# Seven buffers instead of five for the modulation rows' weights, three of their sums before the last early block, and the last convolution of u ahead of its unit's sums

**Trace summary.** One profiled execution on the slowest core, in us unless ns is written; L12 is line 12 of the kernel. 1 busy time (PEld: TensorE's weight loads), 2 busy tenths in 40 slices (PEclk: granted clock), 3 DMA queues, 4 the chain that ended last, 5 costly groups with the idle time before them and its releaser, 6 DMA issues.

```text
span 1010.7 us, 12580 instructions; the slowest of 8 cores (996.2 to 1010.7 us)
## 1 busy us (share of the span) xinstructions
PE 871.0 (86%) x4540; PEld 459.6 (45%) x4540; DVE 349.2 (35%) x484; ACT 190.7 (19%) x321; POOL 119.2 (12%) x211
## 2 busy tenths in 40 slices
PE   3588899988889796989869997999999999887764
PEld 0245566565547685466758423333333333322211
DVE  0132316987567676468767404000000000000002
ACT  0131313431121211235312001011111111100100
POOL 0000001122122222011001000022211221200000
PEclk9988899998999999999999998999999999999998
DMA  8999996979999999966799699999999999999995
GB/s 257 329 340 330 330 322 195 316 232 321 312 320 310 316 323 302 335 220 244 250 325 355 221 309 345 317 333 343 342 335 335 348 339 336 341 346 336 337 347 194
DMA packets 60247, 313.01 MB, mean 310 GB/s; under 512 B 7224, under 2 KB 7904, under 8 KB 36308
## 3 DMA queue, kind: packets, MB, share of 16 engines
q1 hardware_dynamic: 41674, 244.95, 72.0%
q0 software_dynamic: 18432, 67.12, 20.3%
q10 hardware_dynamic: 80, 0.13, 0.0%
HBM read 311.55 MB, written 0.57 MB: 309 GB/s over the span
## 4 chain that ended last, share of the span: by engine, by line
PE 40%; DMA 28%; SPq 17%; DVE 8%; issue 4%; ACT 2%; DVEq 0%; POOL 0%; POOLq 0%; ACTq 0%
SPq L593 17%; DMA dve_w<-ada 13%; PE ps L1997 11%; DMA wada<-ada 8%; PE ps L1920 4%; DMA ring<-stream 3%; DVE dve_acc L1171 3%; PE ps L1937 3%; PE ps L1904 2%; PE ps L1549 2%; DMA wv<-w_v 2%; PE ps L1540 2%; PE ps L1756 2%; DMA raw<-z_w 2%; PE ps L1798 1%
## 5 line engine op out<-in xcount | busy, mean ns | idle before, releaser
L1997 PE MATMUL ps<-ring,x 128*64 128x512 f32 x704 | 163.2, 604 | 1.8 <-DMA ring<-stream 1.8
L1171 DVE SCALAR_TENSOR_TENSOR dve_acc<-dve_w,cT_s,dve_acc 128x1024 f32<-128x1024 f32 x90 | 115.4, 1282 | 64.6 <-DMA dve_w<-ada 61.4
L2043 PE MATMUL ps<-ring,h_all 128*64 128x512 f32 x352 | 86.0, 611 | 29.5 <-DMA ring<-stream 29.5
L1997 PEld LDWEIGHTS ps<-ring,x 128*64 128x64 f32 x704 | 46.8, 137 | 98.8 <-issue 98.0
L694 POOL DMA_DIRECT2D dve_w<-ada x96 | 51.2, 533 | 339.3 <-DVE dve_acc L1171 173.6
L1500 DVE TENSOR_TENSOR res_f<-ps,gain_f 128x1024 f32<-128x1024 f32 x1 | 1.2, 1224 | 259.9 <-PE ps L2095 259.9
L1549 PE MATMUL ps<-wada,cpad 128*32 128x512 f32 x256 | 42.8, 746 | 38.5 <-DMA wada<-ada 38.5
L2043 PEld LDWEIGHTS ps<-ring,h_all 128*64 128x64 f32 x352 | 25.0, 138 | 87.3 <-issue 87.2
L1075 DVE TENSOR_TENSOR w_lo<-raw,w_hi 128x1024 fp32r<-128x1024 f32 x22 | 26.9, 1221 | 107.8 <-ACT w_hi L769 107.5
L1574 PE MATMUL ps<-hT_hi,w_hi 128*128 128x256 f32 x112 | 33.9, 303 | 26.9 <-DVE w_lo L1075 26.9
L1920 PE MATMUL ps<-ring,x 128*32 128x512 f32 x352 | 46.9, 605 | 0.0
(11 more groups left out here) (289 smaller groups left out, 1305.2 us busy)
## 6 DMA issues: line engine op xcount, KB each, us to landing
ring<-stream SPq DMA_DIRECT2D x147, 1024.0 KB, 28.9
dve_w<-ada POOLq DMA_DIRECT2D x96, 512.0 KB, 9.5
wada<-ada SPq DMA_DIRECT2D x32, 1024.0 KB, 14.7
raw<-z_w SPq DMA_DIRECT2D x54, 512.0 KB, 9.7
late_w<-ada POOLq DMA_DIRECT2D x32, 512.0 KB, 8.6
wv<-w_v SPq DMA_DIRECT2D x16, 512.0 KB, 9.5
xT_s<-xT SPq DMA_DIRECT2D x4, 1536.0 KB, 18.9
xnat_s<-xnat SPq DMA_DIRECT2D x16, 384.0 KB, 14.8
```

Of the source, the lines that this page charges most:

```text
L1171: nc.vector.scalar_tensor_tensor(acc[:], w[:], cT[:, k:k + 1], acc[:], ALU.mult, ALU.add)\
L1997: mm = nc.tensor.matmul(ps[r * OWN:(r + 1) * OWN, bank, :], x1[:, k + e, NT - OWN:], w[:, e * 512:(e + 1) * 512], start=first and e < 2, s ...
L2043: mm = nc.tensor.matmul(ps[r * OWN:(r + 1) * OWN, c, :], h_all[:, x, :], w[:, cols.start + r * step:cols.stop + r * step], start=(x == 0), ...
```

**Timings so far.**

| what | before |
|---|---|
| time, median of 3 | 1015.31 us (1013.6 to 1016.49) |
| the profiled execution: time, span | 1012.3 us, 1010.7 us (cores 996.2 to 1010.7) |
| granted TensorE clock, mean of a core | 0.961 to 0.967 of full speed |
| TensorE, VectorE, ScalarE, GpSimd busy | 86%, 35%, 19%, 12% |
| loads of the program | 311.55 MB read, 309 GB/s over the span |

**Reference program.**

```python
mod = (silu(c) @ w_ada + b_ada).reshape(6, 2048)      # shift, scale, gate, twice
h   = x * (1 + mod[1]) + mod[0]                       # latent tokens; context with mod_c
z   = h @ w_in                                        # q | kv | k_rope | u | v | o | gates
a   = attention(rms(z_q) @ w_uq, rms(z_kv) @ w_ukv, axial rotary)      # 8 heads
u   = silu(dwconv3(z_u, ml_conv_w) + ml_conv_b)       # 1024 channels, 768 tokens
m   = bidirectional_mlstm(u @ w_mq, u @ w_mk, z_v, gates)
y   = concat(a, sigmoid(z_o) * norm(m)) @ w_out
x   = LN(ALPHA * x + mod[2] * y)
g   = (x * (1 + mod[4]) + mod[3]) @ w_up
x   = LN(ALPHA * x + mod[5] * ((silu(dwconv3(g_gate)) * g_up) @ w_down))
```

**Modification.**

- ADA_SLOTS goes from 5 to 7: two more tiles dve_w, in the places that late_w0 and late_w1 have later (offsets -12 and -8). mrows, the front's turned rows, moves from offset 160 (the place of dve_acc0) to -8.
- ADA_FRONT = 3: the sums of tiles 0 to 2 stand on VectorE at the head of the eighth block of the front, before that block's w_lo, and no longer wait for the last turned rows. The numbers that the table fixes for the first units (5, 1, 1, 5, 0, 0, 3, 2, 1) stay, now of tiles 3 onward; the later u units share 74 tiles where they shared 77.
- GpSimd's load of tile 4 waits for the eighth block's turned rows, that of tile 5 for the last low part of h (tile 3 had that wait).
- The first late loads wait for the last use of the buffer whose place they take.
- In the last u unit the convolution stands before the unit's tiles, not after them.
- The semaphore kr_in is folded into mem_in.

```diff
--- before.py
+++ after.py
@@ -154,16 +154,17 @@
 
 ADA_PARTS = 8
 IN_STREAM = 6
-ADA_SLOTS = 5
+ADA_SLOTS = 7
+ADA_FRONT = 3
 DVE_ADA = {}
 _first = {EARLY1: 5, EARLY1 + 1: 1, EARLY1 + 2: 1, U1: 5, U1 + 1: 0, U1 + 2: 0, U1 + 3: 3, U1 + 4: 2, U1 + 5: 1}
 _share = {("u", 0): 5.2, ("u", 1): 4.8}
-_fixed = IN_STREAM * KT - sum(_first.values())
+_fixed = IN_STREAM * KT - ADA_FRONT - sum(_first.values())
 _weight = [_share.get((u[0], u[2]), 0.6) if n > U1 + 5 else 0.0 for n, u in enumerate(UNITS)]
 _weight = [_first.get(n, w * _fixed / sum(_weight)) for n, w in enumerate(_weight)]
-_m = 0
+_m = ADA_FRONT
 for _n in range(NU):
-    _to = round(IN_STREAM * KT * sum(_weight[:_n + 1]) / sum(_weight))
+    _to = ADA_FRONT + round((IN_STREAM * KT - ADA_FRONT) * sum(_weight[:_n + 1]) / sum(_weight))
     for _x in range(_m, _to):
         DVE_ADA.setdefault(_n, []).append(divmod(_x, KT))
     _m = _to
@@ -174,6 +175,8 @@
 LATE_FRONT = sum(LATE_TILES) + LATE_AFTER + sum(LATE_HEADS)
 assert LATE_FRONT + LATE_SUMS == LATE
 LATE_KB = [-12, -8, 36, -4, 80]
+
+LATE_IN = [1, 4, 2, 3, 0]
 
 
 def late_slots():
@@ -302,7 +305,7 @@
     stat = at("stat", [P, 64], 3.6875)
 
     wada = at("wada", [P, 4, 4, 512], 128)
-    mrows = at("mrows", [P, 2, 512], 160)
+    mrows = at("mrows", [P, 2, 512], -8)
     cpad = at("cpad", [P, KT, 32], 178)
     hT_hi = at("hT_hi", [P, KT, TOK], 4, F32R)
     hT_lo = at("hT_lo", [P, KT, TOK], 52, F32R)
@@ -336,7 +339,7 @@
     rot_own = at("rot_own_s", [ROPE, 2, NT], 192.9375)
     own = at("own_s", [P, LB, NT], 193.5)
 
-    dve_w = [at(f"dve_w{i}", [P, ADA], kb) for i, kb in enumerate((194.5625, 152, 156, 164, 168))]
+    dve_w = [at(f"dve_w{i}", [P, ADA], kb) for i, kb in enumerate((194.5625, -12, 152, 156, -8, 164, 168))]
     late_w = [at(f"late_w{i}", [P, ADA], kb) for i, kb in enumerate(LATE_KB)]
     dve_acc = [at(f"dve_acc{i}", [P, ADA], kb) for i, kb in enumerate((160, 172))]
     late_acc = [at(f"late_acc{i}", [P, ADA], kb) for i, kb in enumerate((194.5625, 181))]
@@ -428,7 +431,7 @@
     conv_begun = sem("conv_begun")
     narrow_kept, rope_raw_kept, rope_turned, rope_kept, uk_kept = (
         sem(x) for x in ("narrow_kept", "rope_raw_kept", "rope_turned", "rope_kept", "uk_kept"))
-    kr_in, kr_swapped, kr_ready = sem("kr_in"), sem("kr_swapped"), sem("kr_ready")
+    kr_swapped, kr_ready = sem("kr_swapped"), sem("kr_ready")
     own_turned, sum_ready, root_ready, normed = sem("own_turned"), sem("sum_ready"), sem("root_ready"), sem("normed")
     gate_in, biased, soft_ready, gates_ready, erow_exp = (
         sem(x) for x in ("gate_in", "biased", "soft_ready", "gates_ready", "erow_exp"))
@@ -436,7 +439,7 @@
         sem(x) for x in ("cols_turned", "cols_kept", "tok_done", "tok_kept", "arow_sent"))
     mask_in = sem("mask_in")
     dve_w_in = [sem(f"dve_w_in{s}") for s in range(ADA_SLOTS)]
-    late_in = dve_w_in[1:] + dve_w_in[:1]
+    late_in = [dve_w_in[s] for s in LATE_IN]
     dve_ada_done, pool_own = sem("dve_ada_done"), sem("pool_own")
     dve_summed, row_in, row_ready, row_sent = (sem(x) for x in ("dve_summed", "row_in", "row_ready", "row_sent"))
     dve_own = sem("dve_own")
@@ -547,8 +550,8 @@
                     fetch_row(0)
                     fetch_row(1)
                     sp.wait_ge(ada_used, 32)
-                    sp.dma_start(kr_rot[:], io["kr_rot"]).then_inc(kr_in, 16)
-                    sp.dma_start(swap[:], io["kr_rot"][:, 2 * LAT:]).then_inc(kr_in, 16)
+                    sp.dma_start(kr_rot[:], io["kr_rot"]).then_inc(mem_in, 16)
+                    sp.dma_start(swap[:], io["kr_rot"][:, 2 * LAT:]).then_inc(mem_in, 16)
                 if n == EARLY1 + RAWS - 1:
 
                     sp.wait_ge(z_kept, 1)
@@ -687,7 +690,9 @@
                 i, k = divmod(m, KT)
                 if m == 1:
                     pool.wait_ge(ada_used, 29)
-                elif m == 3:
+                elif m == 4:
+                    pool.wait_ge(mod_turned, 8)
+                elif m == 5:
                     pool.wait_ge(h_lo_ready, KT)
                 if m >= ADA_SLOTS:
                     pool.wait_ge(dve_ada_done, m - ADA_SLOTS + 1)
@@ -701,7 +706,7 @@
                 elif slot > 1:
                     pool.wait_ge(split_done, NS)
                 if former < 0:
-                    pool.wait_ge(dve_ada_done, IN_STREAM * KT - ADA_SLOTS + slot + 1)
+                    pool.wait_ge(dve_ada_done, max(range(LATE_IN[slot], IN_STREAM * KT, ADA_SLOTS)) + 1)
                 pool.dma_start(late_w[slot][:], io["ada25"][IN_STREAM + m // KT, m % KT]).then_inc(late_in[slot], 16)
 
             for m in range(IN_STREAM * KT):
@@ -1088,7 +1093,32 @@
 
 
 
+            def add_ada(m, w, w_in, fill):
+
+                i, k = divmod(m, KT)
+                acc = dve_acc[i % 2] if i < IN_STREAM else late_acc[i - IN_STREAM]
+                dve.wait_ge(w_in, 16 * fill)
+                if k == 0:
+                    if i == 1:
+                        dve.wait_ge(h_lo_ready, KT)
+                    elif 1 < i < IN_STREAM:
+                        dve.wait_ge(dve_summed, i - 1)
+                    elif i == IN_STREAM:
+                        dve.wait_ge(dve_ada_done, m)
+                    nc.vector.tensor_scalar(acc[:], w[:], cT[:, k:k + 1], None, ALU.mult).then_inc(dve_ada_done, 1)
+                else:
+                    dve.wait_ge(dve_ada_done, m)
+                    nc.vector.scalar_tensor_tensor(acc[:], w[:], cT[:, k:k + 1], acc[:], ALU.mult, ALU.add)\
+                      .then_inc(dve_ada_done, 1)
+
+            def add_tiles(tiles):
+                for i, k in tiles:
+                    m = i * KT + k
+                    add_ada(m, dve_w[m % ADA_SLOTS], dve_w_in[m % ADA_SLOTS], m // ADA_SLOTS + 1)
+
             for j in range(8):
+                if j == 7:
+                    add_tiles([(0, k) for k in range(ADA_FRONT)])
                 lo_part(UNITS.index(("early", j, 0)))
                 dve.wait_ge(mod_turned, j + 1)
                 shift, scale1 = slice(PAIR * j, PAIR * j + PAIR), slice(KT + PAIR * j, KT + PAIR * j + PAIR)
@@ -1151,29 +1181,9 @@
                     nc.vector.tensor_scalar(e, e, -1.0, EXP_MAX, ALU.mult, ALU.min)
                     nc.vector.tensor_scalar(m, m, -1.0, None, ALU.mult).then_inc(gates_ready, 1)
 
-            def add_ada(m, w, w_in, fill):
-
-                i, k = divmod(m, KT)
-                acc = dve_acc[i % 2] if i < IN_STREAM else late_acc[i - IN_STREAM]
-                dve.wait_ge(w_in, 16 * fill)
-                if k == 0:
-                    if i == 0:
-                        dve.wait_ge(mod_turned, 8)
-                    elif i == 1:
...
             def add_ada_late(m):
                 slot, _, used = LATE_SLOT[m]
-                fills = len(range((slot + 1) % ADA_SLOTS, IN_STREAM * KT, ADA_SLOTS))
+                fills = len(range(LATE_IN[slot], IN_STREAM * KT, ADA_SLOTS))
                 add_ada(IN_STREAM * KT + m, late_w[slot], late_in[slot], fills + used + 1)
 
             def norm_kv():
@@ -1220,11 +1230,6 @@
                 nc.vector.tensor_tensor(mod_row[1][:], mod_row[1][:], shift_rows[:], ALU.add).then_inc(row_ready, 1)
                 dve.wait_ge(row_ready, IN_STREAM + 1)
                 nc.vector.memset(gate1h[:], 0.0).then_inc(consts_ready, 1)
-
-            def add_tiles(tiles):
-                for i, k in tiles:
-                    m = i * KT + k
-                    add_ada(m, dve_w[m % ADA_SLOTS], dve_w_in[m % ADA_SLOTS], m // ADA_SLOTS + 1)
 
             def rope_heads(c):
                 return qr[:, flat(4 * c, 4 * NT)].rearrange("p (h t) -> p h t", t=NT)
@@ -1279,6 +1284,8 @@
                     add_tiles(tiles[:2])
                     tiles = tiles[2:]
                     lo_part(SPLIT_AHEAD[n])
+                if (kind, c, half) == ("u", UK - 1, 1):
+                    convolve(c)
                 add_tiles(tiles)
                 while step < GATE_STEPS.get(n, 0):
                     gate_step(step)
@@ -1290,7 +1297,7 @@
                     last = nc.vector.tensor_tensor(rope_heads(c), rope_raw[:, c, :].rearrange("p (h t) -> p h t", t=NT),
                                                    rot_own[:, 0:1, :].broadcast_to([ROPE, 4, NT]), ALU.mult)
                     own_chain.after(last)
-                if kind == "u" and half == 1:
+                if kind == "u" and half == 1 and c < UK - 1:
                     convolve(c)
                 if n == UNITS.index(("u", 2, 1)) + 1:
                     dve.wait_ge(tok_done, 1)
@@ -1693,7 +1700,7 @@
                 if (kind, c, half) == ("q", 1, 1):
 
                     pe.wait_ge(z_kept, 2)
-                    pe.wait_ge(kr_in, 32)
+                    pe.wait_ge(mem_in, 32)
                     nc.tensor.matmul(ps[0:ROPE, 4, :], kr_rot[:, 2 * LAT:], krg[0:ROPE, CTX:TOK], start=True,
                                      stop=True).then_inc(kr_swapped, 1)
                 elif n == U1:
@@ -1769,7 +1776,7 @@
```

(2 more changed lines are left out.)

**Forecast.** The prediction took the list of units to be bound by loads. It summed 8.4 us for earlier loads and 3 for the convolution, less about 3 for slowed loads, to about 8 us: 1007 us, range 1000 to 1014.

**After the run.** The edit saved 1.2% of the run time.

The kernel after is faster. It took 1000.37 and 1002.15 us, and the kernel before 1007.11 to 1016.49 us in four executions. The ratio is 0.9884, 95% interval [0.9845, 0.9923], that is about 12 us less. Timed once more on a chip where the kernel before took 1003.83 us, the whole change gave 0.9931 [0.9895, 0.9968]; the median of its nine executions was 993.67 us.

The account below looks back on a forecast made before the run.

Parts of the forecast that it names:

- the units are bound by loads: In the list of units, 220 to 400 us, DMA share is 0.98 to 0.99 while TensorE has idle time.
- five more weight tiles: By the second hole, loads stand five tiles further ahead: 2.6 MB, 8.4 us of transfer moved out of the full stretch.
- two holes in the loads: At 140-160 and 200-220 us, 15 us of unused transfer time, both because five buffers are full while VectorE works elsewhere.
- the early convolution: Last convolution before its unit's tiles: first scores run under remaining sums, 3 to 5 us off the path, 3 counted.
- side effects: About 3 us lost to z_w loads slowed by the deeper queue and late loads that wait for tile 96.
- the rest of the kernel would shift whole: After the units, a chain of TensorE work and stream loads released by it should shift whole; no size given.

**Why the prediction was right in the whole and wrong in parts.**

The forecast was 1007 us from 1015.31, or 8 us less. The measured ratio of 0.9884 is 12 us less, and a second measurement gave 0.9931 or 7 us (10 us by the medians, 1003.83 to 993.67). The forecast said that the units are bound by loads, that five more weight tiles would be on their way by the second of two holes in the loads, that the early convolution would bring 3 us more, that 3 us would be lost to side effects, and that the rest of the kernel would shift whole. In this part a mark is the median of the eight cores: the front's end, the last tile added, and the first row maximum of the attention scores, with which the units are over. "The last chip" is the one on which the kernel before, the whole change, and the whole change with the convolution put back behind the tiles were traced side by side. "The first pair of traces" is that of the kernel before and the kernel after, which the forecast was made for.

**Main cause, right.** The gain comes from weight tiles loaded earlier, in stretches in which the DMA engines stood partly idle. By 200 us 22 tile loads had been issued where there were 17. Over 140 to 220 us the medians of the cores on the last chip add up to 23.0 MB in the whole change and 20.4 MB in the kernel before: 2.6 MB, which is five tiles of 512 KB. At the 330 GB/s of the full stretch that is 7.7 us; the forecast said 8.4. At 380 us the lead was 3.0 MB, or 9.1 us. In the first pair of traces the lead was less, 2.1 MB by 220 us and 2.7 MB or 8.1 us by 380. On the last chip the first row maximum came at 387.4 us against 397.6, or 10.2 us earlier, and the last tile, counted from the front's end, 7.6 us earlier. The deciding runs: with the convolution put back behind the tiles, seven buffers and three sums in the front gave ratios of 0.9882 and 0.9931, as much as the whole change in its two measurements (0.9884 and 0.9931).

A rival was that a deeper queue makes the full stretch itself faster. With seven buffers in use only up to tile 21 and five from there on, the kernel moved 52.7 MB from 220 to 380 us, as much as the 52.7 of the whole change. What it gave up, 1.0 MB against seven buffers throughout, lay in 200 to 220 us.

Busy time by stretch, the kernel before on the last chip, core 1:

```profile
core 1: us, PE busy (x) PEld busy (x) DVE busy (x) ACT busy (x) POOL busy (x), PEclk, DMA share, GB/s
140.00:160.00 20.00, 19.11 (x102) 13.71 (x101) 7.75 (x12) 4.44 (x6) 2.40 (x4) 1.00 0.67 212
160.00:180.00 20.00, 19.45 (x88) 13.10 (x87) 15.28 (x20) 9.84 (x14) 3.17 (x6) 1.00 0.96 311
180.00:200.00 20.00, 16.76 (x73) 10.55 (x72) 18.38 (x20) 7.76 (x12) 2.11 (x4) 1.00 0.86 280
200.00:220.00 20.00, 17.48 (x86) 11.87 (x86) 17.96 (x19) 7.32 (x11) 4.75 (x9) 0.91 0.74 253
220.00:300.00 80.00, 71.51 (x333) 49.05 (x332) 57.49 (x57) 14.74 (x18) 18.93 (x36) 0.98 0.99 328
```

The same of the whole change, same chip and core:

```profile
140.00:160.00 20.00, 19.64 (x108) 12.63 (x108) 8.84 (x14) 4.88 (x7) 0.53 (x1) 1.00 0.76 268
160.00:180.00 20.00, 18.63 (x83) 13.41 (x82) 14.88 (x20) 5.93 (x11) 5.76 (x11) 0.91 0.93 302
180.00:200.00 20.00, 19.73 (x88) 13.21 (x88) 18.52 (x21) 10.61 (x10) 3.17 (x6) 1.00 1.00 341
200.00:220.00 20.00, 17.06 (x84) 10.34 (x83) 18.92 (x21) 8.50 (x15) 3.70 (x7) 1.00 0.69 234
220.00:300.00 80.00, 74.14 (x339) 51.80 (x340) 57.86 (x58) 14.86 (x18) 18.49 (x35) 0.96 1.00 327
```

On this core the difference is in 140 to 200 us, 268 against 212 and 341 against 280 GB/s; from 220 us both run at the same rate. By the medians of the cores the extra bytes are 0.8 MB in 140 to 160 us, none in 160 to 180, 1.2 MB in 180 to 200 and 0.6 MB in 200 to 220. So 2.6 of the 3.0 MB are loads that are not faster but earlier. Nearly half of them came between the two holes that the forecast had named, where the kernel before was at a DMA share of 0.90 (median of the cores) on this chip, and at 0.97 in its first trace.

**The cause of the first hole, wrong.** The forecast said that both holes exist because the five buffers are full while VectorE does other work. That holds for the second, for which GpSimd waits 17.80 us for a sum of VectorE's. In the first only three of the five buffers had a load; the load of tile 3 has a wait of its own, for the last low part of h (the modulated input), because its place was still in use. Timeline of GpSimd, kernel before, core 7:

```profile
160.04 1.87 POOL L694 DMA_DIRECT2D dve_w<-ada  x3 [19.40 <-DVE hT_lo L1086]
...
209.25 0.53 POOL L694 DMA_DIRECT2D dve_w<-ada  x1 [17.80 <-DVE dve_acc L1171]
```

Kernel after, core 6:

```profile
140.53 1.57 POOL L699 DMA_DIRECT2D dve_w<-ada  x3 [138.25 <-PE ps L1556]
153.42 0.53 POOL L699 DMA_DIRECT2D dve_w<-ada  x1 [11.31 <-PE ps L1525]
162.51 3.72 POOL L699 DMA_DIRECT2D dve_w<-ada  x7 [8.56 <-DVE hT_lo L1091]
```

The two new buffers lie in places that are free earlier, so two more loads go out within the first hole. With the two buffers but no sums in the front it ran at 232.5 GB/s over 140 to 160 us (median of the cores), with the sums but five buffers at 186, beside 196 and 205 of the kernel before. The sums in the front do not fill the first hole. They free buffers for the end of the front. Seven loads leave in one piece there, where three did, and five with the sums and five buffers; that these make the extra bytes of 180 to 200 us is argued from their order, not shown by a run of its own.

**The convolution's gain, wrong as a term of its own.** The forecast had the last convolution ahead of its unit's tiles take 3 to 5 us off the path, with the tiles running after it as if they were all there. With that move alone the kernel did not gain: ratio 1.003 [0.9991, 1.007], and the first row maximum came 244.2 us after the front's end against 239.9 and 240.5. The step missed that VectorE, while it waits for the unit's end (4.94 us in one core), adds no tile and so frees no buffer. Six tiles were left and five buffers hold five; the sixth load was issued after 10.98 us of waiting, and its sum ended at 404.2 us. With seven buffers all six loads are out before the convolution. Timeline of VectorE in the whole change, last chip, core 1:

```profile
377.69 1.14 DVE L1201 SCALAR_TENSOR_TENSOR uT<-ps,vecs,uT 128x255 f32<-128x255 f32 x2 [3.51 <-ACT uT L800]
378.94 1.14 DVE L1204 SCALAR_TENSOR_TENSOR uT<-ps,vecs,uT 128x255 f32<-128x255 f32 x2
379.99 8.21 DVE L1111 SCALAR_TENSOR_TENSOR dve_acc<-dve_w,cT_s,dve_acc 128x1024 f32<-128x1024 f32 x6
...
388.47 0.95 DVE L1322 TENSOR_REDUCE stat<-ps 106x1 f32<-106x768 f32 x1
```

All six are added in one piece. With seven buffers the move puts the last tile 1.8 us later from the front's end (227.7 against 225.9) and cuts the time from the last tile to the first maximum from 5.0 to 0.3 us, on the last chip, a net 2.9 us. The first traces of the same two kernels, not taken side by side, show 1.5 us the other way (230.4 against 228.9). The two ratios on the last chip are equal, 0.9931. Whether the move brings anything with seven buffers stays open, between nothing and some 5 us.

**What was lost, right in kind for z_w, nothing seen for late loads.** The forecast took 3 us off for slower loads of z_w and for late loads. What the traces show is a front that ends 1.5 to 1.7 us later (161.6 against 160.1 us, and 159.4 against 157.7 us). The sums in it are not the reason: with them and five buffers its last block took 17.15 us, as without them. The two loads more in the first hole run beside the z_w loads of that stretch. The slowest z_w load issued between 128 and 150 us took 15.9 to 17.0 us (medians of the cores) in the four traces with five buffers and 16.7 to 18.9 us in the seven with seven; on the last chip 17.0 and, in the whole change, 17.6. The last block took 17.1 to 18.0 us with five buffers and 17.3 to 20.0 with seven. One core is not enough for this. In the chain of waits of the kernel before (core 7):

```profile
136.68 15.73 DMA raw<-z_w
```

and of the kernel after (core 6):

```profile
137.33 17.55 DMA raw<-z_w
```

but on the last chip the same chains show 18.33 us in the kernel before and 17.40 us after. So the medians point to loads issued by GpSimd and by SyncE delaying each other, by about 1 us here, but the ranges with five and with seven buffers overlap. The Trainium skill, "Trainium Kernel Development and Optimization", section "Key Constraints", says that loads from all queues run on the same 16 DMA engines and interleave; these medians agree.

**The rest shifts whole, right.** On the last chip the first row maximum came 10.2 us earlier, and the median core's span was 998.5 us before and 987.8 us after, 10.7 us less. In the first pair of traces it was 8.6 us and 8.8 us. In all eleven traces the median core took 599 to 604.4 us from the first row maximum to its end, so the late loads cost nothing that shows.

**The size.** The forecast of 8 us is close to what the median core gained in the first pair of traces, 8.8 us (1004.95 to 996.15). The other 3 us of the measured 12 are luck: the slowest core, which is the time, lay 5.8 us behind the median core in the trace before and 2.7 us in the trace after, and no run shows that the change does that. On the last chip these distances were 4.2 and 3.8 us. The terms on the last chip were 9.1 us for the loads by 380 us where 8.4 were expected, a loss of 1.7 where 3 were, and 0 to 5 for the convolution where 3 were. So the sum came out well although its middle term rests on a step that failed alone.

**The parts do not add up in the time.** Seven buffers alone gave 0.9974 [0.993, 1.0019] and the front's sums alone 0.999 [0.9955, 1.0025]; their product is 0.996, and both together gave 0.9882 and 0.9931. In the traces the path from the front's end to the first row maximum fell by 7.0, 0.9 and, together, 9.0 to 11.0 us against 239.9. In bytes moved by 220 us they do not add up either: 0.7 MB for the buffers and 0.1 MB for the sums alone, but 2.0 to 2.5 MB together. Why seven buffers alone shorten the path by 7.0 us with a lead of only 1.2 MB at 380 us, which is 3.7 us, stays open. How much of the excess in the ratios is real stays open too: the same kernel timed against itself differed by 0.8%.

**What to carry to other kernels.**

Where an engine adds up a stream in program order and each load waits for a buffer that this engine frees, every stretch of other work on it can become a hole in the loads. More buffers fill part of it; sums moved to a time when the engine is idle paid here only together with them. The bytes moved there over the full rate are the gain, as an estimate. Before a hole is put down to full buffers, count the loads issued ahead of it and look at what the issuing engine waits for: in the first hole here it was the place of one buffer. Before an item is put ahead of a stream's sums, count the sums that come after it against the buffers: one more sum than buffers and the last load starts only after the wait. A load moved into a hole may not be free for those beside it, so look at which load of the neighbours ends the stage.

**What the runs showed of the hardware beyond what was expected.**

- Eight cores run the same program on like data, yet in the traced execution of the kernel before their spans were 996.2 to 1010.7 us, and the time is that of the slowest; in other executions in the ratios above they differed by up to 24.8 us. Medians of the cores were steadier: 239.9 and 240.5 us from the front's end to the first row maximum in two executions of the kernel before whose slowest cores differed by 8 us (1010.7 and 1002.6).
- An unchanged kernel timed against itself gave 1.0076 [1.005, 1.0103].
- With seven buffers the median load of a dve_w tile took 12.6 to 13.2 us from issue to landing, with five 9.0 to 9.2 us (medians of the cores), at nearly the same rate in 220 to 300 us (327.5 to 332.5 and 322.5 to 329.5 GB/s). With five deep from tile 22 on it took 9.3 us at 329 GB/s, so the extra depth there mostly waits longer.
